# PEER decoder layer on one core: earlier transposes of the dense picks, gates in runs of eight tiles, dense tiles loaded in pairs

### Which function is being tuned?

```python
q = (xt @ wq).reshape(t, PEER_HEADS, 2, D_HALF)
scores = einsum('thpd,hpnd->thpn', q, sub_keys)
s1, i1 = top_k(scores[:, :, 0], 16)
s2, i2 = top_k(scores[:, :, 1], 16)
cand_i = i1[..., :, None] * 128 + i2[..., None, :]
top_s, pos = top_k(s1[..., :, None] + s2[..., None, :], 16)
idx = take_along_axis(cand_i, pos); gate = softmax(top_s)
h = einsum('thkd,td->thk', u_tab[idx], x)
out = einsum('thk,thkd->td', gelu(h) * gate, v_tab[idx])
x = layer_norm(alpha * x + out)
```

### What does the change do?

The transposes of the picks move on TensorE from the start of H = 66 to just behind the first combine of H = 65, and ScalarE's first `spread_right` moves from H = 67 to H = 66. Block 3's normalisation moves from H = 70 to 72 to H = 66 to 68. The gates are stored and read back for eight tiles at a time instead of four, in buffers of their own. The tiles of u and v are loaded two at a time, 8 KB per partition, into the same memory as before. A pair of tiles now shares 256 expert rows, even ones in the first and odd ones in the second, so VectorE first converts each pick to its new tile and row (`pick_places`).

```diff
+GATES = 8
+def ends_at(b):
+    return (2, 3, 4) if b == 4 else (6, 7, 8)
...
-        du = [over_w(f"du{i}", [P, KT, P], D * i) for i in range(4)]
+        du_pair = [over_w(f"du{i}", [P, 2, KT, P], 2 * D * i) for i in range(2)]
+        du = [t[:, i, :, :] for t in du_pair for i in range(2)]
...
-        stage = [over_late(f"stage{i}", [P, NKEY // 4, STAGE, 4], NKEY * STAGE * i) for i in range(2)]
-        dv = [over_late(f"dv{i}", [P, D], D * i) for i in range(4)]
+        stage = [over_late(f"stage{i}", [P, NKEY // GATES, STAGE, GATES], NKEY * STAGE * i) for i in range(2)]
+        dv_pair = [over_late(f"dv{i}", [P, 2, D], 2 * D * i) for i in range(2)]
+        dv = [t[:, i, :] for t in dv_pair for i in range(2)]
-        dgt = [t[:, :].rearrange("p (t a) -> p t a", a=4) for t in (x1_next, x1_now)]
+        dgt = [over_late(f"dgt{i}", [P, DT, GATES], 4 * D + DT * GATES * i) for i in range(2)]
...
-            def tile_u(i):
-                eng.dma_start(du[i % 4][:, :, :].rearrange("p k n -> p (k n)"), u_t[i]).then_inc(du_in[i % 4], 16)
+            def tiles_u(m):
+                eng.dma_start(du_pair[m % 2][:, :, :, :].rearrange("p a k n -> p (a k n)"), u_t[m]).then_inc(du_in[m % 2], 16)
...
             for i in range(NKEY):
-                if i % 4 == 0:
-                    eng.wait_ge(*((da_ready, i - 4) if i >= 8 else (spread_mm, NSPREAD)))
-                    eng.dma_start(dgt[i // 4 % 2].rearrange("p (k t) a -> p k (t a)", k=NSTAGE),
-                                  g_d[:, :, i * STAGE:(i + 4) * STAGE].rearrange("k p n -> p k n")
-                                  ).then_inc(dgt_in[i // 4 % 2], 16)
-                if i >= 4:
-                    eng.wait_ge(dv_mm, i - 3)
-                eng.dma_start(dv[i % 4][:, :], peer_v[i * P:(i + 1) * P, :]).then_inc(dv_in[i % 4], 16)
-                if i + 4 < NKEY:
+                if i % GATES == 0:
+                    if i >= 2 * GATES:
+                        eng.wait_ge(da_ready, i - GATES)
+                    eng.dma_start(dgt[i // GATES % 2][:, :, :].rearrange("p (k t) a -> p k (t a)", k=NSTAGE),
+                                  g_d[:, :, i * STAGE:(i + GATES) * STAGE].rearrange("k p n -> p k n")
+                                  ).then_inc(dgt_in[i // GATES % 2], 16)
+                if i % 2 == 0:
+                    if i >= 4:
+                        eng.wait_ge(dv_mm, i - 2)
+                    eng.dma_start(dv_pair[i // 2 % 2][:, :, :], peer_v[i * P:(i + 2) * P, :].rearrange(
+                        "(p a) d -> p a d", a=2)).then_inc(dv_in[i // 2 % 2], 16)
+                if i % 2 and i + 4 < NKEY:
                     eng.wait_ge(du_mm, i + 1)
-                    tile_u(i + 4)
+                    tiles_u((i + 3) // 2)
...
                     eng.drain()
+                    spread_right(0)
                 for q in SPREADS.get(H, ()):
-                    if q == 0:
-                        spread_right(0)
...
-                if b and p == 6:
+                if b and p == ends_at(b)[0]:
                     final_std(b - 1)
-                if b and p == 8:
+                if b and p == ends_at(b)[2]:
                     store(b - 1, res)
...
-                if H == PICKED + 1:
-                    by_pick_transposed()
...
                     if s >= lag:
                         combine(H, s - lag)
+                    if H == PICKED and s == 0:
+                        by_pick_transposed()
...
+            def pick_places():
+                eng.drain()
+                eng.tensor_copy(key_u[:, :, :, :], picks[:, :, :, :])
+                eng.drain()
+                eng.tensor_scalar(key_bit[:, :, :, :], key_u[:, :, :, :], 1, None, ALU.bitwise_and)
+                eng.tensor_scalar(key_half[:, :, :, :], key_u[:, :, :, :], 1, None, ALU.logical_shift_right)
+                eng.drain()
+                eng.scalar_tensor_tensor(out=picks[:, :, 0, :], in0=key_half[:, :, 0, :], scalar=2.0,
+                                         in1=key_bit[:, :, 1, :], op0=ALU.mult, op1=ALU.add)
+                eng.scalar_tensor_tensor(out=picks[:, :, 1, :], in0=key_bit[:, :, 0, :], scalar=float(NKEY // 2),
+                                         in1=key_half[:, :, 1, :], op0=ALU.mult, op1=ALU.add)
             def pick_gates():
+                pick_places()
...
-                eng.tensor_tensor(da[i % 4], dg[i % 4][:, :], dgt[i // 4 % 2][:, :, i % 4], ALU.mult).then_inc(da_ready, 1)
+                eng.tensor_tensor(da[i % 4], dg[i % 4][:, :], dgt[i // GATES % 2][:, :, i % GATES], ALU.mult).then_inc(da_ready, 1)
...
-                if b and p == 6:
+                if b and p == ends_at(b)[0]:
                     moments(halves_of(res), fin_var)
-                if b and p == 7:
+                if b and p == ends_at(b)[1]:
...
-        "u_t": a["peer_u"][0].reshape(NKEY, NKEY, KT, P).transpose(0, 3, 2, 1).reshape(NKEY, P, D),
+        "u_t": a["peer_u"][0].reshape(NKEY // 2, P, 2, KT, P).transpose(0, 4, 2, 3, 1).reshape(NKEY // 2, P, 2 * D),
```

More of the change, by code:

```diff
@@ L267, in build @@
         dtot = sb("dtot", [P, 2, NPICK])
+        key_u, key_bit, key_half = (nc.alloc_sbuf_tensor_at(n, [P, DB, 2, P], U32, offset=late_at + 4 * 2 * DB * P * i)
+                                    for i, n in enumerate(("key_u", "key_bit", "key_half")))
         count = sb("count", [P, P])
@@ L345, in build @@
         g_written = [sem(f"g_written{i}") for i in range(2)]
-        du_in = [sem(f"du_in{i}") for i in range(4)]
-        dv_in = [sem(f"dv_in{i}") for i in range(4)]
+        du_in = [sem(f"du_in{i}") for i in range(2)]
+        dv_in = [sem(f"dv_in{i}") for i in range(2)]
         dgt_in = [sem(f"dgt_in{i}") for i in range(2)]
@@ L504, in _ @@
                     eng.wait_ge(sc_mm, 2 * QT)
-                    for i in range(4):
-                        tile_u(i)
+                    for m in range(2):
+                        tiles_u(m)
             for k in range(2):
@@ L797, in spread_out @@
                 eng.activation(stage[k % 2][:, :, t:t + SPREAD, :].rearrange("p g t a -> p t g a"),
-                               ps[:, bank:bank + 2, :].rearrange("p b (t g a) -> p (b t) g a", g=NKEY // 4, a=4),
+                               ps[:, bank:bank + 2, :].rearrange("p b (t g a) -> p (b t) g a", g=NKEY // GATES, a=GATES),
                                ACT.Copy).then_inc(spread_ev, 1)
@@ L1154, in dense_u @@
             def dense_u(i):
-                eng.wait_ge(du_in[i % 4], 16 * (i // 4 + 1))
+                eng.wait_ge(du_in[i // 2 % 2], 16 * (i // 4 + 1))
                 if i == 2:
@@ L1165, in dense_v @@
             def dense_v(i):
-                eng.wait_ge(dv_in[i % 4], 16 * (i // 4 + 1))
+                eng.wait_ge(dv_in[i // 2 % 2], 16 * (i // 4 + 1))
                 eng.wait_ge(da_ready, i + 1)
@@ L1604, in tile_gates @@
                     eng.wait_ge(dv_mm, i - 3)
-                eng.wait_ge(dgt_in[i // 4 % 2], 16 * (i // 8 + 1))
+                eng.wait_ge(dgt_in[i // GATES % 2], 16 * (i // (2 * GATES) + 1))
                 eng.wait_ge(dg_ready, i + 1)
-                eng.tensor_tensor(da[i % 4], dg[i % 4][:, :], dgt[i // 4 % 2][:, :, i % 4], ALU.mult).then_inc(da_ready, 1)
+                eng.tensor_tensor(da[i % 4], dg[i % 4][:, :], dgt[i // GATES % 2][:, :, i % GATES], ALU.mult).then_inc(da_ready, 1)
             def dot(H, s):
```

### Where does the old version spend its time?

One profiled execution on the slowest core, in us unless ns is written; L12 is line 12 of the kernel. 1 busy time (PEld: TensorE's weight loads), 2 busy tenths in 40 slices (PEclk: granted clock), 3 DMA queues, 4 the chain that ended last, 5 costly groups with the idle time before them and its releaser, 6 DMA issues.

```text
span 3125.2 us, 32098 instructions
## 1 busy us (share of the span) xinstructions
PE 2842.8 (91%) x8858; PEld 1627.0 (52%) x8858; DVE 2346.0 (75%) x5052; ACT 788.4 (25%) x1478; POOL 1813.2 (58%) x1595
## 2 busy tenths in 40 slices
PE   8999899897998889969499986778999999999997
PEld 7887644343443334424244442355666666666664
DVE  5656688867688787878778989889667766677766
ACT  4776212111332323321121121166200000010000
POOL 0000367777777777777777777756555544445542
PEclk9999999998999999989799998899999999999999
DMA  5223689999999999999999999989999999999996
GB/s 179 97 99 127 251 309 373 407 383 367 398 362 372 385 362 394 408 365 390 327 383 369 361 325 343 347 336 397 384 401 401 391 389 393 396 391 378 395 396 255
DMA packets 319570, 1077.34 MB, mean 345 GB/s; under 512 B 32305, under 2 KB 65073, under 8 KB 318385
## 3 DMA queue, kind: packets, MB, share of 16 engines
q0 software_dynamic: 221184, 805.40, 67.5%
q1 hardware_dynamic: 96928, 265.36, 22.6%
q10 hardware_dynamic: 1296, 4.72, 0.4%
HBM read 1052.29 MB, written 23.07 MB: 344 GB/s over the span
## 4 chain that ended last, share of the span: by engine, by line
PE 59%; DVE 21%; DMA 7%; issue 5%; POOL 3%; DVEq 3%; ACT 2%; ACTq 0%; SPq 0%; POOLq 0%
PE ps L1161 13%; PE ps L1127 13%; PE ps L1170 13%; DVE u_area L1612 8%; PE ps L920 7%; PE ps L911 6%; DMA v_rows<-peer_v_dram,id_now 3%; DMA u_area<-peer_u_dram,id_now 2%; DVE acc L1637 2%; PE ps L1026 2%; POOL v_rows L559 2%; PE ps L935 1%; POOL u_area L549 1%; PE ps L1150 1%; PE ps L997 1%
## 5 line engine op out<-in xcount | busy, mean ns | idle before, releaser
L559 POOL DMA_INDIRECT v_rows<-peer_v_dram,id_now x768 | 938.6, 1222 | 562.4 <-DVE acc L1637 285.0
L1127 PE MATMUL ps<-v_rows,diag 128*128 128x512 f32 x1912 | 890.1, 623 | 203.8 <-ACT diag L751 108.3
L549 POOL DMA_INDIRECT u_area<-peer_u_dram,id_now x768 | 846.2, 1102 | 330.4 <-issue 206.4
L1127 PEld LDWEIGHTS ps<-v_rows,diag 128*128 128x128 f32 x1912 | 376.5, 201 | 686.0 <-issue 551.7
L1612 DVE CUSTOM_DVE_ANT_0 u_area<-u_area,x_now 128x1024 f32<-128x1024 f32 x504 | 594.1, 1223 | 97.8 <-DMA u_area<-peer_u_dram,id_now 90.8
L1161 PE MATMUL ps<-v_area,du 128*128 128x256 f32 x2048 | 462.7, 379 | 0.0
L1161 PEld LDWEIGHTS ps<-v_area,du 128*128 128x128 f32 x2048 | 389.8, 190 | 106.0 <-issue 60.2
L1637 DVE SCALAR_TENSOR_TENSOR acc<-v_rows,wact,acc 128x1024 f32<-128x1024 f32 x286 | 367.5, 1285 | 31.3 <-DMA v_rows<-peer_v_dram,id_now 4.1
L1612 DVE CUSTOM_DVE_ANT_0 u_area<-u_area,x_area 128x1024 f32<-128x1024 f32 x264 | 318.0, 1221 | 11.7 <-DMA u_area<-peer_u_dram,id_now 6.2
L741 ACT ACTIVATE hact<-hdot 128x8 f32<-128x8 f32 x96 | 20.0, 208 | 1101.2 <-DVE hdot L1612 1101.2
L911 PE MATMUL ps<-x_area,w_area 128*128 128x512 f32 x640 | 279.9, 593 | 0.0
(11 more groups left out here) (228 smaller groups left out, 2958.2 us busy)
## 6 DMA issues: line engine op xcount, KB each, us to landing
du<-u_t_dram SPq DMA_DIRECT2D x128, 512.0 KB, 11.1
dv<-peer_v_dram SPq DMA_DIRECT2D x128, 512.0 KB, 12.3
w_area<-w_mix_dram SPq DMA_DIRECT2D x64, 512.0 KB, 6.4
w_area<-w_q_dram SPq DMA_DIRECT2D x32, 576.0 KB, 6.9
gate_scratch<-stage SPq DMA_DIRECT2D x8, 2048.0 KB, 10.3
u_area<-peer_u_dram,id_now POOLq DMA_INDIRECT x768, 8.4
v_rows<-peer_v_dram,id_now POOLq DMA_INDIRECT x768, 7.9
w_area<-w_gb_dram SPq DMA_DIRECT2D x16, 640.0 KB, 5.8
```

The lines of the kernel that those rows point to most:

```text
L549: eng.indirect_dma_start(u_ring[s], None, peer_u, bass.IndirectOffsetOnAxis(ap=id_now[:, H // 2 % 2, k:k + 1], axis=0)).then_inc(u_in[s], 16)
L559: eng.indirect_dma_start(v_ring[s], None, peer_v, bass.IndirectOffsetOnAxis(ap=id_now[:, H // 2 % 2, k:k + 1], axis=0)).then_inc(v_in[s], 16)
L1127: mm = eng.matmul(ps[:, j, :], diag[:, s, :], v_ring[s][:, j * HALF:(j + 1) * HALF], start=False, stop=False, skip_group_check=True)
```

### How long did it take before?

| what | us |
|---|---|
| median of 3 runs (lowest to highest) | 3126.29 (3114.89 to 3131.7) |
| the profiled execution's own time | 3126.99 |
| its span in the trace | 3125.2 |
| TensorE busy, whole span | 2842.8 (91%) |
| VectorE busy, whole span | 2346.0 (75%) |
| GpSimd busy, whole span | 1813.2 (58%) |
| 2026 to 2037: TensorE / VectorE busy | 10.78 / 1.62 of 11 |
| 2037 to 2069: TensorE / VectorE busy | 21.28 / 24.65 of 32 |
| 2069 to 2217: TensorE / VectorE busy | 127.16 / 137.84 of 148 |
| 2300 to 3000: TensorE busy, granted clock | all of it, 1.00 |
| 2230 to 3125: VectorE's waits for gates read back from DRAM | 115.3 + 93.7 |
| 2200 to 3125: TensorE's waits | 3.7 (VectorE's gates) + 1.6 (a tile of v) |

### Faster or slower?

The kernel now needs 0.51% less time.

The changed kernel takes 3105.87 us (median of 5 runs, 3105.15 to 3110.3) against 3122.25 us of the kernel before beside it (5 runs, 3114.89 to 3131.7): 16.4 us less, a ratio of 0.9949 with a 95% interval of 0.9936 to 0.9962. The profiled execution took 3110.3 us, its span is 3108.6 us, against 3125.2 before.

A forecast was written before the change was run, and what follows sets the result against it. The prediction took the spread of the last two blocks' gates, with VectorE nearly full, and TensorE's never-idle dense stage as what matters. Terms -6 - 1.5 + 1.5 gave about -6 to -7 us: 3119 us, range 3107 to 3133.

The forecast's parts named there:

- the first load of gates: Before the first value tiles: twice as large, it may cost 1 to 3 us once; +1.5 in the sum.
- The hole before the spread: Hand-over before the gates' spread: VectorE's 9.52 us wait goes, less 3.3 for arithmetic; dense stage starts about 6 us earlier.
- the subtraction of the arithmetic: On VectorE, ahead of the gates: new operations on the picks cost 3.0 to 3.6 us, subtracted as 3.3.
- The block normalisation that changed places: Block 3's normalisation only changes its place on the same engine; no gain or cost was given.
- The dense stage: TensorE's 128 tiles, 6.97 us each: nothing on the critical engine is removed; TensorE waited only 5.3 us in all.
- The tail: VectorE finishes block 5 2.3 us after TensorE; gates never late may give 1 to 2 us back.
- The way to the other side: 1 MB loads, asked two tiles ahead, come 0.5 us late per pair: about 3152 us; slower by over 0.5% had chance 0.13.

### Why was the prediction wrong?

The change took 16.4 us off 3122 us where 6 to 7 us were forecast. The main cause is two gains of similar size: the earlier hand-over of the picks (9.4 us; the profiled execution gave 1.4 of them back by reaching the hand-over later), and a dense stage freed of its stalls and of its late end (6.4 and 2.3 us), 16.6 us together. The forecast had the first one too small by a third, put the stalls at nothing, and added a cost of 1.5 us for the first load of gates that did not appear.

**The hole before the spread.** The forecast said that VectorE waits 9.5 us for the transposes, pays 3.3 us for new arithmetic, and so the dense stage starts 6 us earlier. The wait did go, and the stretch from the first combine behind which the transposes now stand to the dense stage shrank by 9.4 us (197.97 to 188.58). With the hand-over alone on the old kernel, without the new arithmetic, it shrank by 10.0 us, and the kernel took 3115.15 against 3126.91 us. The mis-sized term is the subtraction of the arithmetic: it took 2.3 us on VectorE, but the two stretches differ by only 0.6 us. The hole that mattered was TensorE's. It had waited 8.19 us for the first factor of the spread that ScalarE makes, and then ran the first spread at a granted clock of 0.50, 3.75 us instead of 1.95. Now ScalarE's factor is ready 7.5 us and VectorE's 1.1 us before TensorE comes to its first spread. Why not more of the 2.3 us shows over the whole stretch stays open: at the second spread TensorE did wait for VectorE, 1.38 us. The stretch itself varies by some 3 us: the kernels with the early hand-over took 185.3 to 188.6 us for this stretch, the two without it 198.0 and 198.5.

**The block normalisation that changed places.** The forecast gave it nothing, and rightly: with it put back, the kernel was 0.9948 of the old one, against 0.9949 with the full change.

**The dense stage.** This is the step that failed. The forecast said that nothing on the critical engine is removed there, although it named 5.3 us of waits, and it took 892.4 / 128 = 6.97 us as the price of a tile. A tile costs 6.887 us in the undisturbed part of the stage, so 128 tiles and the seeding make 885.0 us: the stage had lost 7 us, 5.3 in two waits and 1.6 in matmuls at a lower granted clock (0.69) right behind the longer wait. One wait was for a tile of v whose request had taken 7.44 us to issue, the other for gates whose load took 30.1 us to land. They went: the stage lasts 885.96 us. With gates for four tiles alone put back it lasted 885.80 us, with single tiles alone 885.09 us, and with both put back 890.73 us, with a wait of 3.7 us and an issue of 9.35 us again. So the stalls come from the combination: loads of gates in 1024 pieces of 512 bytes every four tiles, in one queue with tiles of 128 pieces each. Either halving of the pieces is enough. That the number of pieces in this queue is the cause is what these runs agree with: the queue moved 96928 packets in the kernels with stalls and 78496, 80288 and 61856 in those without, while the single tiles took as many loads as before. It remains an inference, from one execution of each kernel. How many pieces the queue takes before an issue is held up was not measured, nor why only the long issues of the first 90 us stopped TensorE, when others of 3 to 5.4 us came later.

**The tail.** The forecast gave 1 to 2 us because gates would never be late. The gain is 2.3 us, but the reason was another. VectorE waited as long for gates as before (211.6 us against 209.0), since each load is still asked for only one tile ahead of its use and takes 20.3 us. But with runs of eight the last load belongs to tile 120 and not 124, and VectorE has caught up by the end. With runs of four put back it ended block 5 3.3 us after TensorE, with runs of eight 0.6 us before it. In the four kernels with runs of four the last normalisations began 1.2 to 3.4 us behind TensorE's end, in the four with runs of eight 0.1 us.

**The way to the other side.** The fear was that 1 MB loads, asked for two tiles before use, would come late. They landed in 9.0 and 8.4 us, less than the 11.1 and 12.3 us of the 512 KB loads, and TensorE waited 0.3 us in all. The first, larger load of gates, for which 1.5 us had been put in the sum, cost no more than that 0.3 us either.

The Trainium skill, page "DMA: Bandwidth & Descriptors", section "Queues, rings and completion order", says that each DMA engine takes turns between its queues packet by packet. If a packet holds about as many pieces whatever their size, then larger pieces give a queue more bytes per turn against the gathers. The landing times are in line with this (1 MB tiles of u in 8 KB pieces landed in 9.0 us, with only the tiles put back 512 KB in 4 KB pieces in 10.8 us), but no run here shows the turns themselves.

### What carries over to other kernels?

Compute the length that a stage would have with its matmuls alone and subtract it from the measured length before saying that nothing can be gained there: an engine that was busy for 99% of the stage still lost 7 us here, and part of it stood in no wait but in slower matmuls behind one. When engines hand over to each other, find for each of them how long it stands idle at the hand-over, and reckon with the one whose wait ends last; arithmetic added to an engine that is not that one can be nearly free. Compare stretches that begin at the same instruction, not times from the start of the span: here the latter differ by up to 14 us between executions. When two edits both cut the same load on a queue, test them one at a time and also both away, since each alone can look useless.

### What was not expected of the hardware?

With the number of pieces kept, twice the bytes hardly lengthened the landing time of a gate load: 1024 pieces of 512 bytes took 19.2 us and 1024 pieces of 1 KB 20.3 us with the tiles in pairs, 18.1 and 18.7 us with single tiles. The DMA engines, with the gathers on them, were busy all the time (share 0.98 to 1.01). The Trainium skill, page "DMA: Bandwidth & Descriptors", section "Specifications", gives 512 bytes as the smallest transfer for line rate. In this busy queue the rate per load still nearly doubled from 512 bytes to 1 KB (27 to 50 KB per us, the load's size over its landing time); the landing time holds the wait in the queue too, so this is no measure of the line rate.

An issue on SyncE's queue is not always a short instruction: in the three kernels that had both kinds of small loads, the issue of a tile behind an early load of gates took 7.2 to 9.4 us instead of 0.33 us.

After 8.19 us without work TensorE ran its next 16 matmuls of 128x128 at a granted clock of 0.50 (1.2 GHz) in 3.75 us; without that wait they ran at 1.00 (2.4 GHz) in 1.95 us. After a wait of only 3.7 us in the dense stage the clock fell too, to a mean of 0.69 over the next 4.8 us. A wait of TensorE can cost more than its own length.
